# A hybrid decoder layer on eight cores: projection orders, load places, POOL's early products, and where the output weights are split

## What was changed

Seven things are changed.

1. In block 0, ACT's `copy_row(1)` comes ahead of `lam` and `squares(2)`. SP's loads of `qk_gain`, `xs_raw` and the ssm tables' `par`, `bc` and `sign` move from the start to b = 1, between `load_tokens(4)` and `load_x(3)`.
2. The last three own weight pieces are loaded in one DMA into `qT_gates`, at b = `SAMPLE` once the recurrence has passed all history.
3. POOL's `state_weights(0, 2)` moves from the projection's end into the attention stage; ACT's sigmoid comes ahead of `qk_root`; the store of the sample's rows, of its recurrence state and the far loads move behind the border.
4. In the attention stage the halves of `cache_v` are no longer loaded; they are at the start of the ssm stage. The history loads are split 1, 1, 2 over the last visits. POOL's last two `state_weights` stand between its key copies.
5. The sample's scaling goes from DVE to ACT (`scale`); `history(6)` and `history(7)` move ahead of the turn and the values on PE, `history(5)` and `history(6)` on DVE ahead of the new tokens' sums and of `spread`.
6. In the gate stage ACT makes five highs of the output weights and DVE three lows.
7. In the output stage ACT and DVE make the rest; POOL makes none.

```diff
@@ projection, SP
             load_tokens(1)
             load_x(2)
-            sp.dma_start(qk_gain[:], ...).then_inc(qk_gain_loaded, 16)
             load_tokens(2)
-            sp.dma_start(xs_raw[:], t["xT_s"]).then_inc(xs_loaded, 16)
-            for name in ("par", "bc", "sign"):
-                sp.dma_start(T[name][:], t[f"ssm_{name}"]).then_inc(par_loaded, 16)
...
-                if b == OWN0:
-                    for i in pieces(1, 2)[2 + RING:]:
-                        load_piece(i)
                 if b + 3 <= SAMPLE:
                     load_tokens(b + 3)
+                if b == 1:
+                    ... xs_raw, par, bc, sign, qk_gain
                 if 1 <= b < HB - 2:
                     load_x(b + 2)
...
                 if b == SAMPLE:
                     for i in pieces(1, 2)[2:2 + RING]:
                         load_piece(i)
+                    sp.wait_ge(carried, HB)
+                    sp.dma_start(last_raw, part_of(1, 2)[:, 2 + RING:]).then_inc(last_loaded, 16)
...
             first_loads(sp, t, early)
-            store_z(last_tile(OWN_S))
-            sp.wait_ge(carried, HB + 1)
-            sp.dma_start(t["lru_s"], h_s[:]).then_inc(state_out, 16)
-            far_loads(sp, t, early)
@@ projection, ACT
                 if b == 0:
+                    copy_row(1)
                     act.activation(lam[:, 0], vec[:, 3], ACT.Abs).then_inc(lam_act, 1)
...
-                if b + 1 <= SAMPLE:
+                if 2 <= b + 1 <= SAMPLE:
                     copy_row(b + 1)
@@ projection, POOL
-            pool.wait_ge(z_done, last_tile(OWN_S) + 1)
-            state_weights(nc, pool, keep, early, 0, WEIGHTS_EARLY)
@@ attention, SP
-CACHE_LOADS = {3: (0, (0, CACHE // 2)), 5: (0, (CACHE // 2, CACHE)), 7: (1, (0, CACHE // 2)), 9: (1, (CACHE // 2, CACHE))}
+CACHE_LOADS = {3: CACHE_HALVES[0], 5: CACHE_HALVES[1]}
+            ... stores of z_sample and h_s
+            far_loads(sp, t, early)
@@ attention, POOL
-            state_weights(nc, pool, keep, early, WEIGHTS_EARLY, 6)
+            state_weights(nc, pool, keep, early, 0, WEIGHTS_FIRST)
...
+                if len(TILES) // 3 + 2 <= tile.u < len(TILES) // 3 + 4:
+                    n = WEIGHTS_FIRST + tile.u - len(TILES) // 3 - 2
+                    state_weights(nc, pool, keep, early, n, n + 1)
@@ ssm, SP
+            for at in CACHE_HALVES:
+                sp.dma_start(late["cache"][:, 1, at], t["cache_v"][:, at]).then_inc(late["v_cached"], 16)
@@ ssm, ACT
             for k in range(STAGE_LAG, STAGES):
+                if k == STAGE_LAG + 2:
+                    sample.scale(act)
@@ the sample
+    def scale(self, act):
+        act.wait_ge(self.den_inv, 1)
+        for x in range(PAIRS):
+            m = act.activation(self.w[:, x], self.w[:, x], ACT.Copy, scale=self.den[:, x:x + 1])
+        m.then_inc(self.scaled, 1)
...
-        for x in range(PAIRS):
-            m = dve.tensor_scalar(w[:, x], w[:, x], self.den[:, x:x + 1], None, ALU.mult)
@@ gate, ACT and DVE
+                if m == 0:
+                    act.wait_ge(late["wo_loaded"], 16 * KT)
+                    for k in range(HIGHS_AHEAD - 2):
+                        out_weight_high(act, late, k)
                 act.wait_ge(z_biased, m + 1)
...
+            for k in range(HIGHS_AHEAD - 2, HIGHS_AHEAD):
+                out_weight_high(act, late, k)
...
+            out_weight_low(v, late, 0)
...
+            for k in range(1, LOWS_AHEAD):
+                out_weight_low(v, late, k)
             v.wait_ge(rooted, 1)
@@ output, POOL and DVE
-            for k in POOL_ROWS:
-                pool.wait_ge(w_hi_done, k + 1)
-                nc.gpsimd.tensor_tensor(w_lo[:, k], w_raw[:, k], w_hi[:, k].bitcast(F32), ALU.subtract).then_inc(w_split_pool, 1)
...
             norm(0, 0)
+            for k in ATT_ROWS:
+                out_weight_low(v, late, k)
             join(1, 1, 0)
```

109 lines of the change are left out of this document (65 added, 44 removed).

## What the kernel has to compute

```
z = rms_norm(x) @ w_in            -> xa, ga, u, gb, q, k, v, gc
xc = causal_conv(xa); ya = rg_lru(xc) * silu(ga)          # recurrence with gates
yb = gelu(s5_ssm(u)); yb = yb * sigmoid(yb @ glu_w + glu_b) * silu(gb)
q, k = rms_norm per head
yc = combine(attention over (window, step) in (128,1), (512,4), (2048,16)) * silu(gc)
y = [rms_norm(ya), rms_norm(yb), rms_norm(yc)];  x = x + y @ w_out
```

## Where the time went without the edit

| what | us |
|---|---|
| median of three runs | 889.97 |
| the profiled execution | 892.9 |
| its span (core 5, the slowest) | 891.1 |
| spans of the other cores | 877.7 to 885.6 |
| PE busy | 791.1 (89%) |
| DVE, ACT, POOL busy | 528.6, 452.4, 289.6 |
| projection ends, attention starts | 607.7 |
| ssm, gate, output start | 700.2, 792.7, 816.7 |
| DVE has passed the history's recurrence (`carried` 16) | 504.5 |
| SP issues the sample's rows and the states | 505.0 to 509.1 |
| SP issues at the projection's end | 603.3 to 606.4 |
| SP issues w_out | 767.5 to 775.1 |

### Its profile

One profiled execution on the slowest core, in us unless ns is written; L12 is line 12 of the kernel. 1 busy time (PEld: TensorE's weight loads), 2 busy tenths in 40 slices (PEclk: granted clock), 3 DMA queues, 4 the chain that ended last, 5 costly groups with the idle time before them and its releaser, 6 DMA issues. The chain is left out here.

```text
span 891.1 us, 13653 instructions; the slowest of 8 cores (877.7 to 891.1 us)
## 1 busy us (share of the span) xinstructions
PE 791.1 (89%) x5037; PEld 656.9 (74%) x5037; DVE 528.6 (59%) x1081; ACT 452.4 (51%) x879; POOL 289.6 (33%) x464
## 2 busy tenths in 40 slices
PE   4599899999999999999998969967997797984897
PEld 4599898888888888888886668725874583773683
DVE  4478787473674664655646751465652398457854
ACT  5688888265464374373455631545761231066431
POOL 0022333600588887800000000037598275000300
PEclk9889999999999999999999979986995598896899
DMA  8845443321322312403053330039789302432233
GB/s 258 224 135 193 143 142 111 121 96 39 130 75 81 127 63 95 128 17 104 33 169 100 83 63 16 31 85 266 230 239 301 77 1 27 136 115 76 66 90 116
DMA packets 50383, 102.50 MB, mean 115 GB/s; under 512 B 10618, under 2 KB 35922, under 8 KB 47482
## 3 DMA queue, kind: packets, MB, share of 16 engines
q1 hardware_dynamic: 50316, 101.63, 38.3%
HBM read 81.39 MB, written 19.62 MB: 113 GB/s over the span
## 5 line engine op out<-in xcount | busy, mean ns | idle before, releaser
L789 PE MATMUL tok_ps<-w_hi,x_hi 128*128 128x512 f32 (+2 forms) x512 | 199.6, 390 | 7.6 <-DVE w_lo L1041 7.6
L790 PE MATMUL tok_ps<-w_lo,x_hi 128*128 128x512 f32 (+2 forms) x512 | 193.5, 378 | 0.0
L791 PE MATMUL tok_ps<-w_hi,x_lo 128*128 128x512 f32 (+2 forms) x512 | 192.5, 376 | 0.0
L764 PE MATMUL ch_ps<-x_hi,w_hi 128*128 128x256 f32 (+1 forms) x432 | 131.1, 303 | 11.4 <-DVE w_lo L1041 11.4
L765 PE MATMUL ch_ps<-x_lo,w_hi 128*128 128x256 f32 (+1 forms) x432 | 123.6, 286 | 0.0
L766 PE MATMUL ch_ps<-x_hi,w_lo 128*128 128x256 f32 (+1 forms) x432 | 123.5, 286 | 0.0
L789 PEld LDWEIGHTS tok_ps<-w_hi,x_hi 128*128 128x128 f32 (+1 forms) x512 | 94.7, 185 | 28.8 <-DVE w_lo L1041 7.8
L939 ACT ACTIVATE z<-tok_ps,rs 128x1024 f32<-128x1024 f32 (+2 forms) x38 | 33.9, 908 | 158.7 <-PE tok_ps L791 125.6
L791 PEld LDWEIGHTS tok_ps<-w_hi,x_lo 128*128 128x128 f32 (+1 forms) x512 | 94.6, 185 | 21.8 <-issue 0.5
L790 PEld LDWEIGHTS tok_ps<-w_lo,x_hi 128*128 128x128 f32 (+1 forms) x512 | 95.0, 186 | 20.7 <-issue 0.6
L1089 DVE SCALAR_TENSOR_TENSOR xc<-yaT_xa,few,xc 128x256 f32<-128x256 f32 x144 | 83.0, 580 | 27.4 <-ACT xc L908 22.6
(11 more groups left out here) (384 smaller groups left out, 1644.7 us busy)
## 6 DMA issues: line engine op xcount, KB each, us to landing
x_tok<-in_x_tok SPq DMA_DIRECT2D x32, 512.0 KB, 4.5
...
```

What stands on the lines that cost most here:

```text
L764: pe.matmul(out, w_hi[:, k, cols], xh[:, k, 0:n], start=(k == 0), stop=False)
L789: pe.matmul(out, xh, w_hi[:, k, c0:c1], start=(k == 0), stop=False)
L790: pe.matmul(out, xh, w_lo[:, k, c0:c1], start=False, stop=False)
L791: last = pe.matmul(out, xl, w_hi[:, k, c0:c1], start=False, stop=(k == KT - 1))
```

## Timing with the edit

The edit saved 2.7% of the run time.

The changed kernel takes 863.93 us in the median of three executions (863.48 to 865.78; a fourth, of 931.55 us, in which one die ran at a lower clock, is left out, as such executions are in every ratio below). Four executions of the kernel before give 888.43. The ratio is 0.973 (95%: 0.969 to 0.976): 2.7% faster, 0.5 us from the forecast 863.4 and inside its own range. The profiled execution takes 863.9 us with a span of 862.1 on core 3; before it was 892.9 and 891.1 on core 5 (forecast 866.3).

What follows compares the result with a forecast made beforehand. PE works almost all the time, so six named stalls and their half-clock tails were taken to count. The terms 2.6 − 10.0 − 6.9 − 5.5 + 0 − 6.8 = −26.6 gave 866.3 us profiled, median 863.4, own range 857 to 868.

Steps and rivals of the forecast that it cites:

- 1 start: Projection's start: earlier tokens −2.2, x_raw(3) behind five loads +4.3, clock +0.5; +2.6 us, bounds −4 to +5.
- 2 own weights: Projection's own weights: one earlier load removes PE's 7.6 us stall and 2.5 us half-clock tail; −10.0 us.
- 3 and 4, border and attention: Projection's end and all of attention: +2.5 − 5.6 − 3.8, together −6.9 us, bounds −3 and −13.
- 5 ssm: Sample in ssm: scaling moves to ACT, both DVE sums still held by POOL, turn stays at 747.9; −5.5 us.
- 6 gate: Gate stage: extra highs and lows fit into existing waits, 0 us; up to +3 if output weights load late.
- 7 output: Output stage: DVE's join freed from POOL's lows, PE's 4.1 us stall and 2.5 us tail go; −6.8 us.
- 3, border and first half: Border 7.4 us earlier, but PE stalls 7 us at tile 4 for keys: 0 there, +2.5 us clock behind.
- 4, second half: Attention's later tiles: without cache_v between loads, waits for v_tiles go, −5.6, and half clock eases, −3.8 us.
- A: Rival: loads decide; tile 4 stalls with longer half clock, attention −3, start +5; median 870 us, chance 0.20.
- B: Rival: all gains pay; attention −13, sums not or only partly held, start 0; median 852 us, chance 0.19.
- C: Rival: removed stalls come back at the next late thing, half the gains lost; median 878 us, chance 0.07.
- D: Rival: slower; tile 4's stall keeps the clock down until ssm, up to 36 us, 899; chance 0.04.

Runs made afterwards that it cites:

- x_first: Changed kernel with x_raw(3) loaded ahead of the five moved loads in block 1; ratio to the kernel before 0.969 (0.964 to 0.973).
- ring_own: Changed kernel with the last three own weight pieces loaded through the ring again; ratio to the kernel before 0.978 (0.976 to 0.980).
- products_back: Changed kernel with POOL's state_weights(0, 2) back at the projection's end; ratio to the kernel before 0.972 (0.970 to 0.974).
- z_wait: Changed kernel with POOL's key copy, not DVE, waiting for the store of the sample's rows; ratio to the kernel before some 0.975 (two executions).
- cache_back: Changed kernel with cache_v loaded in attention again, history loads still split 1, 1, 2; ratio to the kernel before 0.977 (0.973 to 0.981).
- pool_lows: Changed kernel with the last three output weight lows made by POOL again, not DVE; ratio to the kernel before 0.980 (0.974 to 0.985).

## Review

### Why the prediction was right, and where it was wrong

The total was within 2.4 us in the profiled execution (forecast −26.6, measured −29.0), and by place on the slowest cores:

| step | forecast | slowest cores | mean of the cores |
|---|---|---|---|
| 1 start | +2.6 | +5.0 | +2.3 |
| 2 own weights | −10.0 | −10.1 | −8.1 |
| 3 and 4, border and attention | −6.9 | −9.1 | −7.2 |
| 5 ssm | −5.5 | −8.4 | −6.2 |
| 6 gate | 0 | +0.4 | 0.0 |
| 7 output | −6.8 | −6.8 | −7.0 |
| sum | −26.6 | −29.0 | −26.2 |

That the sum is so near is in part luck: some terms are too large and others too small, and one place was another than the step said.

**1, start: mechanism right, two terms too small.** The late `x_hi` and the wait of PE came where they were said. The load came 5.7 us later rather than 4.3: the rate of the earlier trace rows, mostly of large loads, was taken for five that are small or spread one row over 128 partitions. By the measured delay these ran at 0.975 MB / 5.7 us = 171 GB/s. And the clock behind the 7.51 us of stall costs more than the 0.5 us that was added: about 2.2. Before the stall PE was 1.5 us ahead, behind it and its half clock 8.4 us late. Then 3.3 of that are absorbed: a stall of 1.6 us of the kernel before is not there any more, and behind a stall of 1.9 us that both kernels have, only the kernel before loses 1.5 us at half clock. +5.0 is the upper bound that was given. The mean of the cores, +2.3, is near the forecast; in the other seven traces with this start it is +0.5 to +1.9. x_first shows that it was all this one place: 4.2 us come back with one line moved.

**2, own weights: right on the core for which it was worked out.** But a stall read on the slowest core is not the stall of the kernel: in the mean it is −8.1, and undoing it (ring_own) costs 5.3 us at the end.

**3, border and first half: the number right, the place wrong.** The border came 8.3 us earlier by itself, for 7.4 forecast. The step said that nothing of the earlier border passes tile 4. On the slowest cores tile 4's scores come at 622.99 for 628.21, 5.2 earlier, and 5.1 of that is what steps 1 and 2 had brought: nothing passed. products_back shows the same from the other side. What the step missed is the stop itself. It looked for it at tile 4, for the keys; it was behind the first tile, for the sample's stores. Step 2 says of six other stores that nobody waits for them; step 3 never asked it of the stores that the change moves behind 3.3 MB of loads, and DVE's first instruction waits for one of them. That the number held rests on what z_wait found: without the first stop there is the second, 2.2 to 8.1 us, as forecast (7). That the two end so close together is luck, no step of the forecast. The forecast's +2.5 for the clock behind tile 4 did not come on top. The half clock lay behind the earlier stall, 2 us at 0.50 and 4 at 0.62, at full speed 1.0 + 1.5 = 2.5 us less, and so ahead of tile 4, inside what the first half lost anyway. That is the difference between −6.9 and −9.1.

**4, second half: right in size on the slowest core.** From tile 4's scores to ssm it is 63.1 us on the slowest core for 72.1, −9.0 for −9.4. The window of the changed kernel's tail has a clock of 0.74, for 0.51 in the earlier trace rows:

```profile
657.00:690.00 33.00, 26.15 (x532) 17.44 (x530) 11.71 (x48) 8.10 (x31) 25.80 (x17) 0.74 0.79 247
```

The reason was only partly right: `cache_v`'s move carries 2.1 us of it in cache_back; what carries the rest was not separated. In the mean it is 5.9 us.

**5, ssm: size right, one of its two holds wrong.** The −8.4 are in part the core's and not the change's. In the kernel before this stage took 88.6 to 88.9 us on six cores, and 93.4 and 92.4 on cores 3 and 5. PE waited 1.25 us on each of cores 0 and 5 ahead of the same 32 products; core 5 then ran most of them at half clock (granted clock 0.77 in the mean from 760 to 775), core 0 at 1.00. Timelines of the kernel before, core 5 and then core 0:

```profile
765.05 5.80 PE L1978 MATMUL s_pair<-s_uT,s_wv 128*128 128x65 f32 x32 [1.25 <-DVE s_chunked L2141]
```

```profile
756.98 3.79 PE L1978 MATMUL s_pair<-s_uT,s_wv 128*128 128x65 f32 x32 [1.25 <-DVE s_chunked L2141]
```

With what follows, core 5 lost 3.3 us there; why the clock fell on one and not on the other was not tested. Six cores of before against the six of the changed kernel with a held sum give 88.7 to 83.3, −5.4, for −5.5 forecast. The first sum was held on these six cores as the step has it. The part that failed is the other half of "I let them be held as well": no row of before stood for a hold of the second sum beside the memset, and there it takes 0.17 us. So the sums end 2.1 us earlier in the stage than before, where the step let the turn stay; how much of the 5.4 us that is, no run separates. On cores 1 and 3 the first sum slipped through between two products, by tenths of a us, and that gained the stage nothing there.

**6, gate: right where the cover held.** On five cores the stage takes 24.8 us, 1.0 to 1.3 less than the same cores took before. On cores 3 and 7 ACT waited 1.6 and 3.3 us for `w_out`, the sign that was named, and the stage is 2.1 and 3.4 us longer than on these cores before (up to +3 was flagged). In x_first such waits cost 1.8 of the 2.9 us that are lost between attention's start and the end.

**7, output: right.** The 6.4 us were DVE beside POOL's lows; pool_lows brings them back.

**The rivals.** A: its start term came (+5), its half clock behind tile 4 did not; z_wait shows what it would have been, 10 us at 0.50. B: the second sum passed beside the memset on six cores and on two neither was held, as it said, but the stage gained no more than the forecast for it, and its attention part did not come. C: the values at the cache and the own pieces did not come late, the output weights did on some cores. It also came true at a place that it did not name: the 8.3 us that the border itself was earlier (13.4 less 5.1) went into the 9.03 us stall. D: the clock did not stay down through the small tiles; on core 3 it is 1.00 from 612.2 to 657.0, on the other cores 0.96 to 1.00.
